# A two-layer decoder trunk on eight cores: own tokens in four pieces, ones multiplied first, lower bounds and the last logarithms in new places

## The chip, the cores and the metric

The kernel runs as one program on the eight cores of one Trainium2 chip. Every core works alone on its own two blocks of 128 tokens (and on all the earlier tokens that these two need); nothing is exchanged between cores. The metric is the device time of the slowest core in microseconds (us). The engines are TensorE (PE; PEld is its weight load), VectorE (DVE), ScalarE (ACT), GpSimd (POOL) and SyncE (SP, which issues all transfers here).

## What is computed

The reference, cut to what matters (one layer, 2048 tokens, width 1024, float32):

```python
h = rms_norm(x, norm1_w)
hq, hf, hi, hg, fq, fk, fv, ff = split(h @ w_in)      # seven groups of 512 columns, and 8 columns
# HGRN2: f = lb + (1 - lb) * sigmoid(hf); S_t = diag(f_t) S_{t-1} + (1 - f_t) i_t^T; o_t = S_t^T q_t
o_a = rms_norm(S^T hq, hgrn_norm_w) * silu(hg)        # 4 heads of 128
# forgetting attention: logit = norm(fq).norm(fk) + sum of log sigmoid(ff + bias), causal softmax
o_b = softmax(logit) @ fv                             # 8 heads of 64
x = x + concat(o_a, o_b) @ w_out
x = x + relu(rms_norm(x, norm2_w) @ w_up)**2 @ w_down
```

`lb` is a cumulative softmax over layers less its first row; with one layer it is computed and comes to zero.

## The kernel before

All large products are made of three matmuls: each operand is cut into a high part (`_hi`, float32r, made by ACT) and the rest (`_lo`, made by DVE), and hi*hi, hi*lo and lo*hi are added up in a PSUM bank (`three_pass`, L113 to L118). The weights come in groups of 512 columns: HQ, HG, FQ, HF0, FK, FV, HI, HF and then the output and feed-forward groups. A group is four pairs; a pair is two of the eight row blocks of 128 (`d`), 512 KB in one transfer. `load_group` (L229) issues a pair's transfer on SP, `cut_hi` (L238) makes its high part on ACT, `cut_lo` (L256) the rest on DVE.

The raw pairs pass through five places, taken in the order of `PAIR_ORDER` (L59). A transfer into a place waits until `cut_lo` is done with the pair that was there five pairs earlier (L233), and SP is in order, so DVE's progress sets when later weights start to come. The high and low parts have two places each (`SLOT`), HQ, FQ and FK in one, HG, HF0 and FV in the other: the first `cut_hi` of a group waits until PE has finished the group that was there (`wait_used`).

Two passes follow each other. The first pass (`first_pass`) begins with the core's own two blocks, n = 0 and 1 (OWN = 2): for every pair PE takes both blocks, 12 matmuls of 512 columns, in the order of `PAIR_ORDER`: HQ pairs 0, 1, HG pairs 0, 1, HQ 2, 3, HG 2, 3, then FQ, HF0, FK by group; FV follows, block by block in halves of 256 and 264 columns. The own blocks of x arrive in four transfers of 256 KB, each one block and half of its rows. Between the products stand small steps of PE: `turn(r)` transposes the normed queries or keys of a block and waits for `norm_heads` on DVE. A norm is a chain over engines: ACT squares the product (`square_heads`), DVE multiplies it by the weight and sums the squares (`weigh_heads`), POOL takes the roots (`rstd_of_heads`, three small instructions), DVE multiplies by them (`norm_heads`).

DVE's own order in that stretch (L991 to L1020) is written by hand: the two recurrence queries, `lower_bounds` (a reciprocal) and `lower_bounds_left` (three more instructions), the four low parts of HF0, `output_gate` twice, then the norms of FQ among the low parts of FK, then `low_turn`, the low parts of FV, `forget` and the norms of FK. DVE runs them strictly in that order, so one that waits holds all behind it.

After that the first pass goes through the other 14 blocks (`EARLIER` = 14), and ends with HI and the gate sums (`log_sigmoid` on ACT, `gate_sums` on DVE, `gate_products` on PE). The second pass goes through the 14 blocks again for the recurrence, step s = 0 to 13, with attention heads in between; at each step `high_logs` (ACT) and `low_logs` (POOL) cut the logarithms of the forget gates, and PE's `sums(s)` waits for both.

Of the kernel before, what the change touches and what calls it, by code (L numbers as in the profile page):

```python
# [25 lines left out]
P = 128  # L26
BANK = 512
# [31 lines left out]
PAIR_ORDER = [(g, k) for half in (range(PAIRS // 2), range(PAIRS // 2, PAIRS)) for g in (HQ, HG) for k in half]  # L59
# [40 lines left out]
PARTS = S // BANK  # L100

# [51 lines left out]
class Shared:  # L153


    def __init__(self, nc, ctx):
# [3 lines left out]
        def sem(name):  # L160
            return ctx.enter_context(nc.semaphore(name))
# [26 lines left out]
        self.w1_in, self.w1_ready = sem("w1_in"), sem("w1_ready")  # L188
        self.raw_in = [sem(f"raw_in{k}") for k in range(SLOTS)]
# [47 lines left out]

def cut_hi(nc, act, c, g, pairs=range(PAIRS)):  # L238
# [32 lines left out]
class Tiles:  # L271
# [16 lines left out]

    def load_first(self, sp, m, half):
        ds = self.HALVES[half]  # L290
        sp.dma_start(self.raw[:, m, ds], self.x[m][:, ds]).then_inc(self.first_in[OWN * half + m], 16)

    def load(self, sp, m):
        sp.wait_ge(self.lo_done, m + 1)
        sp.dma_start(self.raw[:, m % 2], self.x[m % TT]).then_inc(self.x_in[m % 2], 16)

    def part(self, m, half):

        return (self.ALL, m + 1 + OWN) if half is None else (self.HALVES[half], OWN * half + m + 1)

    def cut_hi(self, act, c, m, half=None):
        ds, count = self.part(m, half)
        if m < OWN:
            act.wait_ge(self.first_in[OWN * half + m], 16)
        else:
            act.wait_ge(self.x_in[m % 2], 16 * (m // 2))
# [6 lines left out]
        self.nc.scalar.copy(self.hi[:, m % 2, ds], self.raw[:, m % 2, ds]).then_inc(self.hi_done, 1)  # L313

    def cut_lo(self, dve, m, half=None):
        ds, count = self.part(m, half)
        dve.wait_ge(self.hi_done, count)
        self.nc.vector.tensor_tensor(self.lo[:, m % 2, ds], self.raw[:, m % 2, ds], self.hi[:, m % 2, ds].bitcast(F32),  # L318
                                     ALU.subtract).then_inc(self.lo_done, 1)

    def product(self, pe, c, out, g, m, first_use, ds=range(DT)):


        for d in ds:
            if d in (ds[0], DT // 2):
                pe.wait_ge(self.lo_done, m + 1 if m < OWN and d < DT // 2 else m + 1 + OWN)
# [5 lines left out]
            if d % 2 == 0:  # L332
                c.wait_hi(pe, g, d // 2)
# [9 lines left out]
    def product_halves(self, pe, c, outs, g, m, first_use, ds=range(DT)):  # L343


        for d in ds:
            if d in (ds[0], DT // 2):
                pe.wait_ge(self.lo_done, m + 1 if m < OWN and d < DT // 2 else m + 1 + OWN)
# [226 lines left out]
def first_pass(nc, c, ctx, block, tiles, arena, head_keys, inp, q_out, k_out, v_out, cum_out):  # L575
# [51 lines left out]
    def _(sp):  # L627
# [129 lines left out]
    def _(act):  # L757
# [36 lines left out]

        tiles.cut_hi(act, c, 0, 0)
        cut_hi(nc, act, c, HQ, (0,))
        tiles.cut_hi(act, c, 1, 0)
        cut_hi(nc, act, c, HQ, (1,))
        cut_hi(nc, act, c, HG, (0, 1))
        tiles.cut_hi(act, c, 0, 1)  # L800
        tiles.cut_hi(act, c, 1, 1)
        cut_hi(nc, act, c, HQ, (2, 3))
        cut_hi(nc, act, c, HG, (2, 3))
# [61 lines left out]
    def _(dve):  # L865
# [28 lines left out]
        def weigh_heads(g, n):  # L894
# [73 lines left out]
        for n in range(OWN):  # L968
            tiles.cut_lo(dve, n, 0)
            cut_lo(nc, dve, c, HQ, (n,))  # L970
        cut_lo(nc, dve, c, HG, (0, 1))
        for n in range(OWN):
            tiles.cut_lo(dve, n, 1)
        cut_lo(nc, dve, c, HQ, (2, 3))
        cut_lo(nc, dve, c, HG, (2, 3))
# [24 lines left out]
        weigh_heads(FQ, 1)  # L1000
        cut_lo(nc, dve, c, FK, (1,))
# [1105 lines left out]
```

## Time and profile before

| | |
|---|---|
| runs | 749.32, 752.57 and 812.97 us; median 752.57 |
| profiled execution | 749.09 us; span of its slowest core (core 1) 747.3 us |
| spans of the eight cores | 744.1 to 747.3 us |
| busy share of the span | PE 98%, PEld 85%, DVE 60%, ACT 53%, POOL 22% |
| HBM over the span | 160 GB/s |

Times in rows are us from the start of the span on core 1 if no core is named. In a timeline a row is: start, length, engine, line, operation, what it writes and reads, count, and in brackets the idle time of the engine ahead of it with what ended it. Matmuls overlap, so a matmul's price is the distance between starts, not its length.

### The profile page before, as it was taken

The numbers are of one execution on the slowest core, as the hardware profiler recorded it, in microseconds if no ns is written. First come the engines' busy times: TensorE is split into PE (matmuls) and PEld (weight loads), VectorE is DVE, ScalarE is ACT, GpSimd is POOL, SyncE is SP. The second block draws the span as 40 slices with busy tenths as digits, with TensorE's granted clock in tenths as the row PEclk, the third lists the DMA queues.
The fourth block names the chain that finished last, engine by engine and source line by source line (L and its number), as shares of the span: only waits on it lengthen the run. The fifth ranks groups of instructions, "written<-read, shape, count | busy, mean of one in ns | idle before, by whom it ended". The sixth has DMA issues, their size and how long they took to land.

```text
span 747.3 us, 11380 instructions; the slowest of 8 cores (744.1 to 747.3 us)
## 1 busy us (share of the span) xinstructions
PE 729.5 (98%) x4397; PEld 638.0 (85%) x4397; DVE 449.3 (60%) x720; ACT 397.2 (53%) x589; POOL 163.7 (22%) x201
## 2 busy tenths in 40 slices
PE   5999899999999999999999999999999999999998
PEld 4777799999989887888888888888889899988996
DVE  4797746766675584564645545466777666564531
ACT  4666544443433265765757575667544656454330
POOL 1012557525253302223131322132400000000000
PEclk9999999999999999999999999999999999999999
DMA  8976575453544396566608051625236577645511
GB/s 220 279 229 200 133 248 171 127 172 125 146 152 127 110 300 192 149 170 182 184 25 216 28 156 55 157 61 162 103 128 212 184 259 234 226 144 195 177 50 56
DMA packets 57829, 120.32 MB, mean 161 GB/s; under 512 B 4016, under 2 KB 32944, under 8 KB 55856
## 3 DMA queue, kind: packets, MB, share of 16 engines
q1 hardware_dynamic: 57776, 119.59, 53.2%
q8 instruction: 35, 0.57, 0.3%
q14 instruction: 18, 0.15, 0.1%
HBM read 104.83 MB, written 14.75 MB: 160 GB/s over the span
## 4 chain that ended last, share of the span: by engine, by line
PE 86%; DMA 5%; DVE 3%; POOL 2%; ACT 1%; issue 1%; SPq 1%; DVEq 0%; ACTq 0%; POOLq 0%
PE banks L116 19%; PE banks L118 19%; PE banks L117 19%; PE banks L1901 4%; PE banks L1900 4%; PE banks L1898 4%; PE banks L1799 3%; PE banks L1813 2%; DMA r_spare<-in_weights 2%; PE banks L535 2%; PE banks L1787 2%; PE banks L1766 2%; PE banks L1790 2%; DVE w_lo L266 1%; PE banks L1820 1%; DMA p_x_tok<-in_x_tok 1%
## 5 line engine op out<-in xcount | busy, mean ns | idle before, releaser
L116 PE MATMUL banks<-w_hi,x_hi 128*128 128x512 f32 (+1 forms) x632 | 225.4, 357 | 1.5 <-DVE w_lo L266 1.5
L118 PE MATMUL banks<-w_hi,x_lo 128*128 128x512 f32 (+1 forms) x632 | 221.3, 350 | 0.0
L117 PE MATMUL banks<-w_lo,x_hi 128*128 128x512 f32 (+1 forms) x632 | 221.1, 350 | 0.0
L116 PEld LDWEIGHTS banks<-w_hi,x_hi 128*128 128x128 f32 x632 | 119.3, 189 | 17.4 <-issue 1.6
L118 PEld LDWEIGHTS banks<-w_hi,x_lo 128*128 128x128 f32 x632 | 119.0, 188 | 17.1
L117 PEld LDWEIGHTS banks<-w_lo,x_hi 128*128 128x128 f32 x632 | 119.3, 189 | 15.3
L261 DVE TENSOR_TENSOR w_lo<-raw,w_hi 128x1024 fp32r<-128x1024 f32 x48 | 56.5, 1220 | 22.4 <-ACT w_hi L246 22.1
L246 ACT CAST w_hi<-raw 128x1024 fp32r<-128x1024 f32 x48 | 47.9, 1047 | 23.4 <-DMA raw<-in_weights 12.4
L313 ACT CAST x_hi<-x_raw 128x1024 fp32r<-128x1024 f32 (+1 forms) x34 | 33.9, 996 | 41.7 <-PE banks L118 36.0
L318 DVE TENSOR_TENSOR x_lo<-x_raw,x_hi 128x1024 fp32r<-128x1024 f32 (+1 forms) x34 | 46.5, 1368 | 8.0 <-ACT x_hi L313 7.9
L251 ACT ACTIVATE w_hi<-raw,w 128x512 fp32r<-128x512 f32 x56 | 36.8, 716 | 16.0 <-DMA raw<-in_weights 13.3
L1901 PE MATMUL banks<-a_ht_hi,w_lo 128*128 128x256 f32 x160 | 45.0, 281 | 0.0
L1900 PE MATMUL banks<-a_ht_lo,w_hi 128*128 128x256 f32 x160 | 45.0, 281 | 0.0
L1898 PE MATMUL banks<-a_ht_hi,w_hi 128*128 128x256 f32 x160 | 44.9, 280 | 0.0
L266 DVE SCALAR_TENSOR_TENSOR w_lo<-raw,w,w_hi 128x512 fp32r<-128x512 f32 x56 | 38.9, 746 | 9.4 <-ACT w_hi L251 9.4
L1306 POOL TENSOR_TENSOR a_kd<-a_key,a_kd 128x512 f32<-128x512 f32 x14 | 18.1, 1294 | 117.0 <-ACT a_kd L1356 117.0
L1543 DVE TENSOR_TENSOR a_pt_lo<-banks,a_pt_hi 128x512 fp32r<-128x512 f32 x48 | 30.8, 681 | 18.5 <-ACT a_pt_hi L1384 18.5
L1520 DVE TENSOR_SCALAR a_v<-banks,rstd 128x512 f32<-128x512 f32 x14 | 10.5, 750 | 50.0 <-PE banks L118 50.0
L1376 ACT ACTIVATE a_p<-a_p,a_low 128x2048 f32<-128x2048 f32 (+1 forms) x16 | 25.3, 1580 | 21.6 <-DVE a_low L1536 21.6
L767 ACT ACTIVATE p_work<-banks,rstd 128x512 f32<-128x512 f32 x18 | 12.4, 688 | 45.8 <-PE banks L118 29.5
L261 DVE TENSOR_TENSOR a_w_lo<-raw,a_w_hi 128x1024 fp32r<-128x1024 f32 x24 | 28.1, 1220 | 13.6 <-ACT a_w_hi L246 13.5
L901 DVE TENSOR_TENSOR p_normed<-banks,small 128x512 f32<-128x512 f32 x18 | 12.4, 689 | 38.9 <-ACT p_work L767 38.9
(248 smaller groups left out, 1614.1 us busy)
## 6 DMA issues: line engine op xcount, KB each, us to landing
raw<-in_weights SPq DMA_DIRECT2D x100, 512.0 KB, 5.6
x_raw<-in_x_t SPq DMA_DIRECT2D x30, 512.0 KB, 4.9
p_x_tok<-in_x_tok SPq DMA_DIRECT2D x16, 512.0 KB, 5.7
keys<-p_turned SPq DMA_DIRECT2D x16, 512.0 KB, 4.1
a_cb<-gate_sums SPq DMA_DIRECT2D x8, 1024.0 KB, 6.7
kst<-keys SPq DMA_DIRECT2D x14, 512.0 KB, 6.4
values<-p_v_stage SPq DMA_DIRECT2D x16, 256.0 KB, 3.3
a_v_raw<-values SPq DMA_DIRECT2D x4, 1024.0 KB, 10.3
```

Of the source, the lines that this page charges most:

```text
L116: nc.tensor.matmul(out, l_hi, r_hi, start=first, stop=False)
L117: nc.tensor.matmul(out, l_hi, r_lo, start=False, stop=False)
L118: return nc.tensor.matmul(out, l_lo, r_hi, start=False, stop=last)
L246: nc.scalar.copy(c.w_hi[SLOT[g]][:, 2 * k:2 * k + 2, 0:BANK], c.raw[slot]).then_inc(c.w_hi_done, 1)
L251: m = nc.scalar.activation(c.w_hi[SLOT[g]][:, d, 0:BANK], c.raw[slot][:, j], ACT.Copy, scale=c.w1[:, d:d + 1])
L261: nc.vector.tensor_tensor(c.w_lo[SLOT[g]][:, 2 * k:2 * k + 2, 0:BANK], raw, c.w_hi[SLOT[g]][:, 2 * k:2 * k + 2, 0:BANK].bitcast(F32), ALU. ...
L266: m = nc.vector.scalar_tensor_tensor(c.w_lo[SLOT[g]][:, d, 0:BANK], raw[:, j], c.w1[:, d:d + 1], c.w_hi[SLOT[g]][:, d, 0:BANK].bitcast(F32 ...
L313: self.nc.scalar.copy(self.hi[:, m % 2, ds], self.raw[:, m % 2, ds]).then_inc(self.hi_done, 1)
L318: self.nc.vector.tensor_tensor(self.lo[:, m % 2, ds], self.raw[:, m % 2, ds], self.hi[:, m % 2, ds].bitcast(F32), ALU.subtract).then_inc(s ...
L1898: nc.tensor.matmul(bank, c.w_hi[SLOT[g]][:, d, hid], ht_hi[:, d, :], start=d == 0 and k % 2 == 0, stop=False, skip_group_check=True)
L1900: nc.tensor.matmul(bank, c.w_hi[SLOT[g]][:, d, hid], ht_lo[:, d, :], start=False, stop=False, skip_group_check=True)
L1901: m = nc.tensor.matmul(bank, c.w_lo[SLOT[g]][:, d, hid], ht_hi[:, d, :], start=False, stop=d == DT - 1, skip_group_check=True)
```

## The change

- `PAIR_ORDER`: HQ and HG alternate pair by pair (HQ 0, HG 0, HQ 1, HG 1, ...).
- The own blocks of x come as a new input `x_own`, already laid out in four pieces: piece k holds both blocks and the two row blocks of pair k (256 KB). HQ's first pair comes in two transfers of 256 KB, with a semaphore each for arrival and for its first high part.
- `WARMING` = 24 float32 matmuls of a matrix of ones with itself stand ahead of everything on PE; they wait only for POOL's memset of `ones`, and their result in a PSUM bank is overwritten later.
- On DVE: the first two low parts of HF0 go ahead of `lower_bounds`, `lower_bounds_left` goes behind FK's second low part, FQ's first weigh and sum go ahead of the output gates (`sum_squares` is now apart from `weigh_heads`), FK's second weigh goes ahead of its first norm.
- On PE: `turn(TURNS)` goes behind the first half of block 1's FV product.
- At the end of the first pass `log_sigmoid` and `gate_sums` go ahead of HF's first pair.
- The low part of the last logarithms (s = 13) is made by DVE instead of POOL, and OUT0's third low part goes behind `low_mix(0)`.

```diff
-PAIR_ORDER = [(g, k) for half in (range(PAIRS // 2), range(PAIRS // 2, PAIRS)) for g in (HQ, HG) for k in half]
+PAIR_ORDER = [(g, k) for k in range(PAIRS) for g in (HQ, HG)]
+WARMING = 24
+def load_first_pair(sp, c, weights):
+    sp.dma_start(c.raw[0][:, 0], weights[HQ, :, 0, :]).then_inc(c.first_w_in, 16)
+    sp.dma_start(c.raw[0][:, 1], weights[HQ, :, 1, :]).then_inc(c.raw_in[0], 16)
+def cut_first_pair(nc, act, c):
+    act.wait_ge(c.w1_ready, 1)
+    for d, (landed, done) in enumerate(((c.first_w_in, c.first_w_hi), (c.raw_in[0], c.w_hi_done))):
+        act.wait_ge(landed, 16)
+        nc.scalar.activation(c.w_hi[SLOT[HQ]][:, d, 0:BANK], c.raw[0][:, d], ACT.Copy, scale=c.w1[:, d:d + 1]).then_inc(done, 1)
...
+        tiles.load_own(sp, 0)
+        load_first_pair(sp, c, inp["weights"])
+        load_group(sp, c, inp["weights"], HG, (0,))
+        for k in range(1, PAIRS):
+            tiles.load_own(sp, k)
+            load_group(sp, c, inp["weights"], HQ, (k,))
+            load_group(sp, c, inp["weights"], HG, (k,))
...
+        cut_lo(nc, dve, c, HF0, (0, 1))
         lower_bounds()
-        lower_bounds_left()
-        cut_lo(nc, dve, c, HF0)
+        cut_lo(nc, dve, c, HF0, (2, 3))
+        weigh_heads(FQ, 0)
+        sum_squares(FQ, 0)
         output_gate(0)
         output_gate(1)
-        weigh_heads(FQ, 0)
...
+        lower_bounds_left()
         norm_heads(FQ, 1)
...
         cut_lo(nc, dve, c, FV, (3,))
+        weigh_heads(FK, 1)
         norm_heads(FK, 0)
-        weigh_heads(FK, 1)
+        sum_squares(FK, 1)
...
+        gate_sums()
         cut_lo(nc, dve, c, HF, (0,))
         inputs(0)
-        gate_sums()
...
+        pe.wait_ge(c.pool_made, 4)
+        for _ in range(WARMING):
+            nc.tensor.matmul(turn_ps[:, 0, 0:P], c.ones[:], c.ones[:], start=True, stop=True)
...
+        job(FV, 1, range(DT // 2))
         turn(TURNS)
-        job(FV, 1, range(DT // 2))
...
-            if s < EARLIER:
+            if s < EARLIER - 1:
                 pool.wait_ge(lnf_hi_done, s + 1)
                 nc.gpsimd.tensor_tensor(lnf_lo[:, s % 2], lnf[:], lnf_hi[:, s % 2].bitcast(F32), ALU.subtract).then_inc(lnf_lo_done, 1)
...
-                    cut_lo(nc, dve, c, OUT0, (1, 2))
+                    cut_lo(nc, dve, c, OUT0, (1,))
+                    last_low_logs()
...
         low_mix(0)
+        cut_lo(nc, dve, c, OUT0, (2,))
```

DVE after the two recurrence queries, before the change (`small<-one_less` of L954 is the reciprocal, `w_lo` the low parts of HF0 in rows 27 to 29, `g_own` the output gates, `p_normed` and `p_qss` the weigh and the sum of FQ's block 0):

```order
22 L873 TENSOR_SCALAR r_q_tok<-banks,rstd 128x512 x2
23 L954 RECIPROCAL small<-one_less 128x512
24 L958 TENSOR_TENSOR one_less<-one_less,small 128x512
25 L960 TENSOR_TENSOR small<-one_less 128x512
26 L962 TENSOR_SCALAR one_less<-small 128x512
27 L266 SCALAR_TENSOR_TENSOR w_lo<-raw,w,w_hi 128x512 x4
28 L266 SCALAR_TENSOR_TENSOR w_lo<-r_spare,w,w_hi 128x512 x2
29 L266 SCALAR_TENSOR_TENSOR w_lo<-raw,w,w_hi 128x512 x2
30 L879 SCALAR_TENSOR_TENSOR g_own<-banks,rstd,p_sig 128x512
```

The same place on DVE in the changed kernel, where line numbers are those of the new file:

```order
24 L890 TENSOR_SCALAR r_q_tok<-banks,rstd 128x512 x2
25 L282 SCALAR_TENSOR_TENSOR w_lo<-raw,w,w_hi 128x512 x4
26 L976 RECIPROCAL small<-one_less 128x512
27 L282 SCALAR_TENSOR_TENSOR w_lo<-r_spare,w,w_hi 128x512 x2
28 L282 SCALAR_TENSOR_TENSOR w_lo<-raw,w,w_hi 128x512 x2
29 L919 TENSOR_TENSOR p_normed<-banks,small 128x512
30 L926 TENSOR_REDUCE p_qss<-p_work 128x8
31 L897 SCALAR_TENSOR_TENSOR g_own<-banks,rstd,p_sig 128x512
32 L900 TENSOR_TENSOR g_own<-g_own,small 128x512
```

The four instructions on the bounds have left the front of the row: the reciprocal stands between HF0's second and third pair, the other three further back (rows 40 to 42 of the new order), and FQ's weigh and sum stand ahead of the gates.

PE's first instructions, before the change and in the changed kernel (`banks` is PSUM, `ones` the matrix that POOL fills at the start):

```order
1 L334 MATMUL banks<-w_hi,x_hi 128x512
2 L335 MATMUL banks<-w_hi,x_lo 128x512
3 L334 MATMUL banks<-w_hi,x_hi 128x512
4 L335 MATMUL banks<-w_hi,x_lo 128x512
5 L339 MATMUL banks<-w_lo,x_hi 128x512 x2
```

```order
1 L1117 MATMUL banks<-ones 128x128 x24
2 L356 MATMUL banks<-w_hi,x_hi 128x512
3 L357 MATMUL banks<-w_hi,x_lo 128x512
4 L356 MATMUL banks<-w_hi,x_hi 128x512
5 L357 MATMUL banks<-w_hi,x_lo 128x512
```

The 24 matmuls of ones are put in front; what follows reads the same, only that its third pair of rows on is HG's and not HQ's second pair.

## Rows read from the trace of the kernel before

**Rows 1.** Spans of the cores: us, mean granted clock of the slowest.
```profile
core 1: 747.3 us, clock 0.999
```
**Rows 2.** Waits of PE, all of the span: total us, times, longest.
```profile
PE banks L334 <- ACT w_hi L251: 8.9, 1, 8.9
PE banks L1082 <- DVE p_normed L910: 1.7, 2, 0.9
...
PE banks L1747 <- POOL a_lnf_lo L1311: 1.1, 1, 1.1
```
**Rows 3.** Timeline of PE, the first products, HQ and HG to FQ.
```profile
10.34 0.63 PE L335 MATMUL banks<-w_hi,x_lo 128*128 128x512 f32 x1
...
10.77 1.05 PE L339 MATMUL banks<-w_lo,x_hi 128*128 128x512 f32 x2
...
12.80 0.39 PE L116 MATMUL banks<-w_hi,x_hi 128*128 128x512 f32 x1
...
13.03 0.39 PE L117 MATMUL banks<-w_lo,x_hi 128*128 128x512 f32 x1
...
30.68 0.40 PE L334 MATMUL banks<-w_hi,x_hi 128*128 128x512 f32 x1
...
33.48 0.40 PE L334 MATMUL banks<-w_hi,x_hi 128*128 128x512 f32 x1
```
**Rows 4.** Groups by line and shape, PE: count, busy us, mean ns, idle ahead.
```profile
L535 PE MATMUL banks<-r_ql,r_kl 128*128 128x128 f32 x112 | 13.8, 275 | 0.0
```
**Rows 5.** Timeline of POOL and ACT, the first 15 us.
```profile
1.22 0.20 POOL L702 MEMSET ones<- 128x128 f32 x1
...
5.28 0.62 ACT L313 CAST x_hi<-x_raw 128x512 fp32r<-128x512 f32 x1 [3.21 <-DMA x_raw<-in_x_t]
7.45 1.33 ACT L251 ACTIVATE w_hi<-raw,w 128x512 fp32r<-128x512 f32 x2 [1.55 <-DMA raw<-in_weights]
...
13.19 1.34 ACT L251 ACTIVATE w_hi<-raw,w 128x512 fp32r<-128x512 f32 x2 [1.33 <-DMA raw<-in_weights]
```
**Rows 6.** Timeline of DVE, 40 to 76 us.
```profile
40.01 3.34 DVE L954 RECIPROCAL small<-one_less 128x512 f32<-128x512 f32 x1
...
45.30 2.74 DVE L266 SCALAR_TENSOR_TENSOR w_lo<-raw,w,w_hi 128x512 fp32r<-128x512 f32 x4
...
50.61 0.74 DVE L879 SCALAR_TENSOR_TENSOR g_own<-banks,rstd,p_sig 128x512 f32<-128x512 f32 x1
...
53.98 0.68 DVE L904 TENSOR_REDUCE p_qss<-p_work 128x8 f32<-128x512 f32 x1
...
57.87 0.69 DVE L910 TENSOR_TENSOR p_normed<-p_normed,p_qrs 128x512 f32<-128x512 f32 x1 [1.89 <-POOL p_qrs L734]
...
63.58 1.41 DVE L266 SCALAR_TENSOR_TENSOR w_lo<-raw,w,w_hi 128x512 fp32r<-128x512 f32 x2
...
75.19 1.40 DVE L266 SCALAR_TENSOR_TENSOR w_lo<-raw,w,w_hi 128x512 fp32r<-128x512 f32 x2
```
**Rows 7.** Timeline of ACT, 39 to 73 us.
```profile
39.76 2.63 ACT L251 ACTIVATE w_hi<-raw,w 128x512 fp32r<-128x512 f32 x4 [0.84 <-DMA raw<-in_weights]
...
48.40 0.71 ACT L767 ACTIVATE p_work<-banks,rstd 128x512 f32<-128x512 f32 x1
...
71.39 1.34 ACT L251 ACTIVATE w_hi<-raw,w 128x512 fp32r<-128x512 f32 x2 [4.37 <-DMA raw<-in_weights]
```
**Rows 8.** Timeline of PE, FV's first product to the first transposed forget gate.
```profile
76.74 0.35 PE L116 MATMUL banks<-w_hi,x_hi 128*128 128x256 f32 x1 [1.46 <-DVE w_lo L266]
...
82.79 0.60 PE L432 MATMUL banks<-ident,r_f_tok 128*128 128x128 f32 x4
```
**Rows 9.** Timeline of DVE, POOL and PE at the last logarithms, 520 to 522 us.
```profile
520.00 2.34 DVE L261 TENSOR_TENSOR w_lo<-raw,w_hi 128x1024 fp32r<-128x1024 f32 x2
...
520.88 2.59 POOL L1311 TENSOR_TENSOR a_lnf_lo<-a_lnf,a_lnf_hi 128x512 fp32r<-128x512 f32 x1 [0.84 <-ACT a_lnf_hi L1371]
...
521.38 1.05 PE L1766 MATMUL banks<-a_v,a_kd 128*128 128x128 f32 x8
```

More of the change, by code:

```diff
@@ L287, in __init__, with load_own @@
         self.hi_done, self.lo_done = (sem(n) for n in ("hi_done", "lo_done"))
[L289 to L291 removed]
+    def load_own(self, sp, k):
+        sp.dma_start(self.raw_own[:, k], self.x_own[k]).then_inc(self.first_in[k], 16)
     def load(self, sp, m):
[L294 removed]
+        sp.wait_ge(self.lo_done, max(m + 1, PAIRS))
         sp.dma_start(self.raw[:, m % 2], self.x[m % TT]).then_inc(self.x_in[m % 2], 16)
[L297 to L299 removed]
@@ L301, in cut_hi, with cut_own_hi, cut_own_lo @@
[L301 to L306, printed above, removed]
+    def cut_own_hi(self, act, k):
+        act.wait_ge(self.first_in[k], 16)
+        self.nc.scalar.copy(self.hi[:, :, 2 * k:2 * k + 2], self.raw_own[:, k]).then_inc(self.hi_done, 1)
+    def cut_own_lo(self, dve, k):
+        dve.wait_ge(self.hi_done, k + 1)
+        self.nc.vector.tensor_tensor(self.lo[:, :, 2 * k:2 * k + 2], self.raw_own[:, k], self.hi[:, :, 2 * k:2 * k + 2].bitcast(F32),
+                                     ALU.subtract).then_inc(self.lo_done, 1)
@@ L307, in cut_hi @@
+    def cut_hi(self, act, c, m):
+        act.wait_ge(self.x_in[m % 2], 16 * (m // 2))
         if 2 <= m < TT + 2:
@@ L312, in cut_hi, with cut_lo, wait_cut @@
             act.wait_ge(c.i_ready, m - 2 - SECOND + 1)
[L313 to L318, printed above, removed]
-                                     ALU.subtract).then_inc(self.lo_done, 1)
+        self.nc.scalar.copy(self.hi[:, m % 2], self.raw[:, m % 2]).then_inc(self.hi_done, 1)
+    def cut_lo(self, dve, m):
+        dve.wait_ge(self.hi_done, m - OWN + PAIRS + 1)
+        self.nc.vector.tensor_tensor(self.lo[:, m % 2], self.raw[:, m % 2], self.hi[:, m % 2].bitcast(F32),
+                                     ALU.subtract).then_inc(self.lo_done, 1)
+    def wait_cut(self, pe, m, d, ds):
+        if m < OWN and d % 2 == 0:
+            pe.wait_ge(self.lo_done, d // 2 + 1)
+        elif m >= OWN and d == ds[0]:
+            pe.wait_ge(self.lo_done, m - OWN + PAIRS + 1)
     def product(self, pe, c, out, g, m, first_use, ds=range(DT)):
         for d in ds:
-            if d in (ds[0], DT // 2):
-                pe.wait_ge(self.lo_done, m + 1 if m < OWN and d < DT // 2 else m + 1 + OWN)
+            self.wait_cut(pe, m, d, ds)
             x_hi, x_lo = self.hi[:, m % 2, d, :], self.lo[:, m % 2, d, :]
@@ L331, in product @@
                 continue
-            if d % 2 == 0:
+            if g == HQ and d == 0:
+                pe.wait_ge(c.first_w_hi, 1)
+            elif d % 2 == 0 or g == HQ and d == 1:
                 c.wait_hi(pe, g, d // 2)
@@ L346, in product_halves @@
         for d in ds:
-            if d in (ds[0], DT // 2):
-                pe.wait_ge(self.lo_done, m + 1 if m < OWN and d < DT // 2 else m + 1 + OWN)
+            self.wait_cut(pe, m, d, ds)
             if first_use and d % 2 == 0:
@@ L793, in lower_bounds @@
             nc.scalar.activation(c.one_less[:], c.one_less[:], ACT.Exp).then_inc(lb_act, 1)
[L795 to L803, printed above, removed]
+        for k in range(PAIRS):
+            tiles.cut_own_hi(act, k)
+            if k == 0:
+                cut_first_pair(nc, act, c)
+            else:
+                cut_hi(nc, act, c, HQ, (k,))
+            cut_hi(nc, act, c, HG, (k,))
         cut_hi(nc, act, c, FQ)
@@ L967, in _ @@
         dve.wait_ge(c.w1_ready, 1)
[L968 to L975, printed above, removed]
+        for k in range(PAIRS):
+            tiles.cut_own_lo(dve, k)
+            cut_lo(nc, dve, c, HQ, (k,))
+            cut_lo(nc, dve, c, HG, (k,))
         dve.wait_ge(c.pool_made, 13)
@@ L2094 @@
         small[:, SMALL_AT["pad"]:] = pad.reshape(P, -1)
-        arrays.append({"x_t": x_t, "x_tok": x_tok, "small": small, **same})
+        x_own = np.ascontiguousarray(x_t[0:OWN].reshape(OWN, P, PAIRS, 2, P).transpose(2, 1, 0, 3, 4))
+        arrays.append({"x_t": x_t, "x_own": x_own, "x_tok": x_tok, "small": small, **same})
     nc = bacc.Bacc("TRN2", target_bir_lowering=False, num_devices=1, dynamic_dma_scratch_size=1024)
```

35 lines of the change are left out of this document (18 added, 17 removed).

## The prediction

> **What bounds the kernel now.** I read the spans of the cores first: core 1 is the slowest, 747.3 us, at a granted clock of 0.999 [rows 1]. Then the table with the busy shares: PE is busy 98% of the span, every other engine 85% or less. So PE sets the time, and a change can win only what PE waits. The list of PE's waits says how little that is: 8.9 us at the start, for the first high part of the weights, then pieces such as the two `turn`s on `p_normed` (1.7 in all) and the last logarithms (1.1) [rows 2]. The timelines of the first 83 us and around 520 us show where the pieces hang. Three things are to be seen there. The first products are 0.43 us apart and later ones 0.23 (10.34 to 10.77, 12.80 to 13.03) [rows 3], the two levels of 1.2 and 2.4 GHz: the clock rose near 12.6, about 3.7 us after PE's first matmul at 8.9. DVE works through the first norms late, and an instruction that is late there delays FV's last low part, for which PE waits 1.46 us at 76.74 [rows 6, 8]. And POOL's last `lnf_lo` ends at 523.47 (520.88 + 2.59) [rows 9].
>
> **The start.** POOL fills `ones` at 1.22 [rows 5], so PE can begin near 1.5. The trace has no multiplied ones at the start, only other float32 matmuls of 128x128: 112 records, 13.8 us, 0.12 each at the high level [rows 4]; two records belong to one float32 matmul, so 24 matmuls are 48 records. At the low level I scale by 0.43/0.23: 0.22 each. All fast they end at 7.5, all slow at 12.1. If the clock rises 3.7 us after their start as it did before [rows 3], 17 records are done at 5.2 and the other 31 end near 9.0; I take that, since nothing else is known to raise it sooner. The first product's data do not come later: x (0.25 MB) is cast at 5.28 and 0.75 MB had landed by 7.45 [rows 5], 0.23 MB a microsecond, so the first 0.25 MB of weights are there near 6.3 and cut by 7.0. So the first product starts at 9.0, where it started before, but at 0.23 a matmul.
>
> Alternating HQ and HG brings later weights sooner into need. From 7.45 (0.75 MB) and 13.19 (2.0 MB issued) [rows 5] the transfers land 0.22 MB a microsecond. HG's first pair (1.25 MB) lands at 9.7, its high part is ready at 11.1 and its low at 12.5, ahead of PE. HQ's second pair (2.0 MB) lands at 13.2, its low part is ready at 15.9, and PE wants it at 15.5: 0.4 us of wait, and some 0.2 later. Eight pairs of 2.80 [rows 3] are 22.4, so FQ starts at 9.0 + 22.4 + 0.6 = 32.0 instead of 33.48.
>
> **The chain on DVE.** Before, after the queries at 40.01: reciprocal 3.34, the three left of the bounds 1.95 (to 45.30), four low parts 5.31 (to 50.61, 1.33 each), gates and weigh 3.37 (to 53.98), sum 0.68, FK's first low, then 1.89 of wait for POOL's roots, which stand 3.2 us after the sum (57.87 less 54.66) [rows 6]. Now, with the same lengths, a weigh taken as 0.6:
>
> - HF0's first high part ends 1.32 after 39.76 (two of them take 2.63) [rows 7], at 41.1. Two low parts end at 43.7, the reciprocal at 47.1, two more low parts at 49.7, weigh and sum of FQ0 at 51.0.
> - Gates (3.37 less 0.6 = 2.8) to 53.8, FK's first low to 55.1. The roots were ready at 54.2, so the 1.89 are gone; norm of FQ0 (0.69) to 55.8, weigh and sum of FQ1 to 57.1, FK's second low to 58.4.
> - The three left of the bounds (1.95) now fill the second wait for roots, to 60.3, when these are ready; norm of FQ1 to 61.0. FK's third low starts at about 60.9 instead of 63.58: 2.7 earlier.
>
> FV's last transfer goes out when DVE has freed its place, behind FK's third low part (five pairs earlier in the order). ACT waited 4.37 us for it and cut it at 71.39 [rows 7]; it comes 2.7 earlier too, so FV's last low part moves from 75.19 to 72.5 and ends at 73.9. ACT's square of FQ0 at 48.40 [rows 7] is in time for a sum at 50.3.
>
> **PE up to the forget gate.** Before, from FQ's start to the wait at FV's last quarter it was 76.74 less 1.46 less 33.48 = 41.8. HF0's first low part, now 42.4 instead of 46.6, takes one wait of 0.7 away; the first `turn` finds its norm at 55.8 with PE there at 55.3, so of the 1.7 in the two waits about 0.7 goes: 40.4 remain, and PE comes at 72.4. It resumes at 74.0 with the low part, 2.7 earlier [rows 8]. So all that the start wins ends as slack of 1.6 us here. Then: before, from 76.74 to the transposed gate at 82.79 it was 6.05, of which FV's last quarter and half of a block are 4.3 (by columns, 2.80 x 1.5) and the turn of the keys itself some 0.6 (as four transposes, [rows 8]); so `turn(TURNS)` waited about 1.2. Behind half a block of work it doesn't. Gain at 82.79: 2.7 + 1.2 = 3.9, I take 4.0 with the small wait behind it. From there on no edit touches the order until the gate sums; these wait for nothing on core 1, so this part is 0.
>
> **The last logarithms.** PE waited 1.1 us [rows 2]. On DVE the subtraction stands behind one low part of OUT0 (520.00 + 1.17) and takes about 0.7, as a norm of the same size does [rows 6]: ready at 521.9, before PE is done with the step (8 matmuls from 521.38, and then the wait to 523.5) [rows 9]. The 1.1 goes; but DVE comes 0.7 later to the scores behind it, and I give back 0.4. Net 0.7, bounds 0 and 1.1. POOL's 2.59 is itself of interest, because DVE ran two low parts (520.00 to 522.34) beside it. The Trainium skill (SBUF — State Buffer, section "SBUF: two separate sides") says that a DVE instruction with two SBUF inputs and a GpSimd one that reads SBUF exclude each other for a whole instruction; the row agrees, as POOL's would have run about 1.1 us from 522.34. By that rule moving it costs DVE less than POOL held back; the sum above is the same with or without it.
>
> **Sum.** 747.3 - 4.0 - 0.7 = 742.6 for core 1's span. The profiled execution took 749.09, that is 1.8 more than the span, so **744.4 us**. Cores that start nearer 744 win similar pieces, so I keep core 1 as the slowest. 749.09 lies 3.5 under the median of the runs shown (752.57) and next to the lowest (749.32); repeats of one kernel thus differ by 3.3. Own range: with the last logarithms at their bounds and the DVE chain 0.9 later (every roots-wait still open) or 1.0 earlier, 742.4 to 746.0.
>
> **Rivals.**
>
> 1. POOL's roots are held up. They now run beside the gates' second multiplies and FK's low part, and one or two of those (0.7 each) may hold each small root back. For it: POOL's 2.59 [rows 9]. Against it: before, the roots ran beside a low part of FK too, and took 3.2. Each norm is then 0.6 later at most once, since 54.2 + 1.4 = 55.6 against 55.1: FV's low part is late by 0.5, and 744.9. Chance 0.10. (This is what the Trainium skill's rule on the shared port, same page and section, would do here.)
> 2. The ones do not raise the clock. They end at 12.1, the first products still run at 0.43, FQ starts at 12.1 + 22.4 + 1.7 + 0.3 = 36.5 (eight products at 0.2 more each), and PE reaches FV's last quarter at 36.5 + 40.4 = 76.9, 2.9 after its low part: 747.3. Against it: the same engine with 0.43 products raised it after 3.7 us [rows 3]. Chance 0.10.
> 3. Slower than before: HF0's first weights come late. Until now their high part (41.1) was needed only at 45.30; now the whole chain of DVE, with FV's last transfer at its end, hangs on it directly, and each microsecond of delay is one of the end. ACT waited 0.84 for this very transfer [rows 7], and the alternation of HQ and HG moves what lies before it. Late by 1 to 4.6 it is 745 to 749, chance 0.10; above 4.7 (a high part after 45.8) the kernel is slower than 749.09, chance 0.05.
> 4. More than forecast: a further wait behind 82.79 goes as well, and the time is 741 to 742.4. Chance 0.04.
>
> **How the numbers follow.** Forecast 0.61; rivals 0.10, 0.10, 0.15 (0.10 and 0.05) and 0.04. The time is that of the likeliest, 744.4. Forecast and rival 1 lie below 746.0; rival 2 reaches 747.3, and a repeat may lie 3.3 above: 749.2 is the upper end, which leaves out little but rival 3's last part. The lower end is 741.5, just under the forecast's. Two per cent, about what a measurement of this kernel can tell from no change, is 15 us. Faster by that would need 734, and PE's waits in all, the start among them, would have to vanish: 0.01. Slower by it would need rival 3 with 15 us of delay, or a place that I have not seen: 0.03. Within 2%: 0.96.
>
> **What would show it.** Right: own products from about 9.0 at once 0.23 apart; FQ at 32; DVE's third low part of FK near 60.9 and no wait of `p_normed` for roots; PE back at FV at 74.0; the transposed gate at 78.8; no wait of PE for `lnf_lo`. Wrong: products 0.43 apart behind the ones; a low part of HF0 on DVE that waits for ACT far beyond 41; a new wait among HQ and HG of more than 2 us; the gain at 79 given back before 520.

## The result, and the profile after

The changed kernel takes 744.81 us (median of 5 runs, 744.15 to 747.82), the kernel before 749.81 us beside it: ratio 0.9939 with an interval of 0.992 to 0.9959, or 4.6 us less. The profiled execution took 745.57 us, 1.7 more than the span of its slowest core. In a few executions some cores ran long stretches at a granted clock of 0.81; the comparisons leave these out, and where they concern an experiment it is said there.

The forecast of 744.4 us is met, but by another core and partly by other terms, whose errors nearly cancel. That is luck as much as reading. The spans of the cores in the changed kernel:

```profile
core 0: 741.3 us, clock 1.000
core 1: 739.9 us, clock 0.999
core 2: 740.1 us, clock 1.000
core 3: 742.3 us, clock 0.999
core 4: 742.0 us, clock 1.000
core 5: 739.8 us, clock 1.000
core 6: 743.9 us, clock 0.998
core 7: 740.6 us, clock 1.000
```

Core 1, on which the sum was made [rows 1], gained 7.4 us; core 6 is now the slowest, and gained 0.4 over its own 744.3. The cores are four pairs of neighbours (0 and 1, 2 and 3, ...), and in most pairs one core is near 740 and the other 2 to 3 us longer. Which of the two it is changes from run to run. That they come in pairs is no chance: in 40 executions of the kernel before, the two cores of a pair ended within 1 us of each other in 2 of 160 cases, neighbours of different pairs in 34 of 160. So below two numbers stand for a kernel: the mean over its executions of the faster and of the slower core of a pair. Before they are 744.2 and 747.3, after 740.2 and 742.6.

Where the time went on the slowest core is read from PE's waits on core 6 (total us, times, longest), the answer to [rows 2]:

```profile
PE banks L117 <- DVE w_lo L282: 2.1, 1, 2.1
PE banks L1117 <- POOL eps_fd L723: 1.5, 1, 1.5
PE banks L1848 <- DVE a_pt_lo L1570: 0.3, 1, 0.3
PE banks L361 <- DVE w_lo L282: 0.2, 1, 0.2
```

The waits for `w_hi` (8.9), the turns and `lnf_lo` are gone; what is left is FV's last low part (2.1). On core 1 that wait is absent altogether. The start, from PE's timeline on core 6, answers to [rows 3]:

```profile
1.48 8.33 PE L1117 MATMUL banks<-ones 128*128 128x128 f32 x48 [1.48 <-POOL eps_fd L723]
9.56 0.48 PE L356 MATMUL banks<-w_hi,x_hi 128*128 128x512 f32 x1
9.88 0.39 PE L357 MATMUL banks<-w_hi,x_lo 128*128 128x512 f32 x1
10.11 0.39 PE L356 MATMUL banks<-w_hi,x_hi 128*128 128x512 f32 x1
10.34 0.40 PE L357 MATMUL banks<-w_hi,x_lo 128*128 128x512 f32 x1
10.91 0.73 PE L361 MATMUL banks<-w_lo,x_hi 128*128 128x512 f32 x2 [0.17 <-DVE w_lo L282]
...
32.47 0.40 PE L356 MATMUL banks<-w_hi,x_hi 128*128 128x512 f32 x1
```

The 48 records of ones end near 9.5, and the first own products come 0.23 apart, not 0.43. The last row is FQ's first product. The chain on DVE of the same core, which answers to [rows 6]:

```profile
41.26 2.74 DVE L282 SCALAR_TENSOR_TENSOR w_lo<-raw,w,w_hi 128x512 fp32r<-128x512 f32 x4 [1.49 <-ACT w_hi L267]
43.91 3.35 DVE L976 RECIPROCAL small<-one_less 128x512 f32<-128x512 f32 x1
...
50.33 0.67 DVE L926 TENSOR_REDUCE p_qss<-p_work 128x8 f32<-128x512 f32 x1
...
55.03 0.68 DVE L932 TENSOR_TENSOR p_normed<-p_normed,p_qrs 128x512 f32<-128x512 f32 x1
...
60.74 0.69 DVE L932 TENSOR_TENSOR p_normed<-p_normed,p_qrs 128x512 f32<-128x512 f32 x1 [0.72 <-POOL p_qrs L753]
61.35 1.41 DVE L282 SCALAR_TENSOR_TENSOR w_lo<-raw,w,w_hi 128x512 fp32r<-128x512 f32 x2
...
73.01 1.40 DVE L282 SCALAR_TENSOR_TENSOR w_lo<-raw,w,w_hi 128x512 fp32r<-128x512 f32 x2
```

FK's third low part starts at 61.35 instead of 63.58, FV's last one at 73.01 instead of 75.19. Where core 6 parts from core 1 is ACT's cut of FV's last pair, here on core 1 and then on core 6:

```profile
64.84 1.34 ACT L267 ACTIVATE w_hi<-raw,w 128x512 fp32r<-128x512 f32 x2 [1.61 <-DMA raw<-in_weights]
...
69.21 1.34 ACT L267 ACTIVATE w_hi<-raw,w 128x512 fp32r<-128x512 f32 x2 [5.25 <-DMA raw<-in_weights]
```

Its transfer goes out when FK's third low part has ended (61.2 on core 1, 62.7 on core 6). It is cut 3.6 us later on the one and 6.5 us later on the other. All eight cores fall into these two kinds, one of each in every pair: 3.6 to 3.7 us on cores 1, 2, 5 and 7, 6.3 to 6.5 on cores 0, 3, 4 and 6. In the kernel before it was 3.6 to 4.0 and 5.7 to 6.4. On cores 0, 3 and 4 PE waits 0.6 to 1.4 us for it, and loses another 0.3 to 0.6 us against core 5 near 105 us; on cores 3 and 4 the keys near 287 add 0.4 to 0.5.

### The profile page after: what moved, and what is told of

It is laid out like the page before. It is cut to its first block, busy times and chain, and to the rows that moved or that the text cites. A ratio compares the mean times of both kernels' runs of the same rounds, so it can differ in the third digit from the quotient of the medians.

```text
span 743.9 us, 11493 instructions; the slowest of 8 cores (739.8 to 743.9 us)
## 1 busy us (share of the span) xinstructions
PE 736.4 (99%) x4445; PEld 646.6 (87%) x4445; DVE 449.4 (60%) x721; ACT 397.1 (53%) x589; POOL 162.2 (22%) x200
## 4 chain that ended last, share of the span: by engine, by line
PE 89%; DMA 4%; DVE 4%; SPq 1%; issue 1%; ACT 1%; POOL 0%; DVEq 0%
PE banks L117 20%; PE banks L119 19%; PE banks L118 19%; PE banks L1936 4%; PE banks L1935 4%; PE banks L1933 4%; PE banks L1834 3%; DMA raw<-in_weights 3%; PE banks L1848 2%; DVE w_lo L282 2%; PE banks L556 2%; PE banks L1822 2%; PE banks L1825 2%; PE banks L1855 2%; PE banks L1801 2%; DMA r_spare<-in_weights 2%
## 5 line engine op out<-in xcount | busy, mean ns | idle before, releaser
L328 ACT CAST x_hi<-x_raw 128x1024 fp32r<-128x1024 f32 x30 | 31.4, 1047 | 37.2 <-PE banks L119 36.5
L332 DVE TENSOR_TENSOR x_lo<-x_raw,x_hi 128x1024 fp32r<-128x1024 f32 x30 | 43.8, 1461 | 4.7 <-ACT x_hi L328 4.7
L267 ACT ACTIVATE w_hi<-raw,w 128x512 fp32r<-128x512 f32 x54 | 35.4, 716 | 15.6 <-DMA raw<-in_weights 9.3
```

The lines of the kernel that those rows point to most:

```text
L267: m = nc.scalar.activation(c.w_hi[SLOT[g]][:, d, 0:BANK], c.raw[slot][:, j], ACT.Copy, scale=c.w1[:, d:d + 1])
L328: self.nc.scalar.copy(self.hi[:, m % 2], self.raw[:, m % 2]).then_inc(self.hi_done, 1)
L332: self.nc.vector.tensor_tensor(self.lo[:, m % 2], self.raw[:, m % 2], self.hi[:, m % 2].bitcast(F32), ALU.subtract).then_inc(self.lo_done, 1)
```

## The experiments

All are edits of the changed kernel, except `chain_only`. The last two columns are the mean spans of the faster and the slower core of a pair:

| kernel | time against before (95%) | faster core | slower core |
|---|---|---|---|
| before | 1 | 744.2 | 747.3 |
| changed | 0.9939 (0.992 to 0.9959) | 740.2 | 742.6 |
| no_ones | 0.9963 (0.9946 to 0.9979) | 741.6 | 744.8 |
| chain_only | 0.9967 (0.995 to 0.9985) | 742.4 | 745.4 |
| old_logs | 0.9935 (0.9917 to 0.9954) | 741.1 | 743.7 |
| old_gates | 0.9933 (0.991 to 0.9955) | 740.2 | 742.5 |
| chain_no_ones | 1.0003 (0.9985 to 1.0022) | 744.7 | 747.8 |
| chain_hf0 | 0.9984 (0.997 to 0.9999) | 744.3 | 746.4 |
| one_first | 0.9933 (0.9912 to 0.9953) | 740.4 | 743.0 |
| early_fv | 0.9933 (0.991 to 0.9957) | 740.3 | 742.6 |
| late_hi | 0.9938 (0.9913 to 0.9962) | 740.1 | 742.4 |
| early_late | 0.9962 (0.9949 to 0.9976) | 740.8 | 743.6 |

The two means of the kernel before are 743.9 to 744.5 and 747.1 to 747.5 in the three groups of executions that the runs stand beside. So a difference of half a microsecond in this table says little by itself.

**What the start is worth.** Without the ones:

```diff
-WARMING = 24
+WARMING = 0
```

> The changed kernel without the 24 multiplied ones (their result is read by nobody). In the changed kernel the best cores span 739.8 us and the slowest 743.9, where PE waits 2.3 us for FV's last low part. Theory 1: on the slowest core the start is slack before that wait, so the time stays within 1 us of the changed kernel; the best cores, which have no such wait, lose what the eight products at the low clock cost, 1.7 us less the 0.9 that PE waits for HQ's first low part anyway: 740.5 to 741.6. Theory 2: the gain of the change is that of the start, and it all comes back: the slowest core and the best ones both lose 1.5 us or more. Theory 3: the ones do nothing, since the first weights are cut only at 8.1: best cores still 739.8.

PE's timeline on its core 1, the first products:

```profile
9.26 0.76 PE L356 MATMUL banks<-w_hi,x_hi 128*128 128x512 f32 x1 [9.26 <-ACT w_hi L251]
9.82 0.63 PE L357 MATMUL banks<-w_hi,x_lo 128*128 128x512 f32 x1
10.25 0.63 PE L356 MATMUL banks<-w_hi,x_hi 128*128 128x512 f32 x1
10.68 0.63 PE L357 MATMUL banks<-w_hi,x_lo 128*128 128x512 f32 x1
```

They are 0.43 apart again, the level of 1.2 GHz, until 14.4. FQ starts at 33.2 to 35.4 on the eight cores, 34.0 in the mean, against 32.7 with the ones. Before the change it was 34.0 too: without the ones the alternation, the pieces of x and the split first pair together move FQ's start by nothing. (No run has the ones with the old order of transfers.)

The faster cores lose 1.4 us, as theory 1 had it. The slower ones lose 2.2, against theory 1; that everything comes back, as theory 2 has it, holds for neither, since the change brought 4.0 and 4.7. Some of the start was slack at FV: PE waits there 0.6 us on three cores of `no_ones`, in the changed kernel 0.6 to 2.1 on four. But the same three cores wait 1.2 us for a bank near 107, where the changed kernel waits 0.3 at most.

**What the chain is worth.** `old_chain` puts DVE's order and the turn back in the changed kernel:

```diff
-        cut_lo(nc, dve, c, HF0, (0, 1))
         lower_bounds()
-        cut_lo(nc, dve, c, HF0, (2, 3))
-        weigh_heads(FQ, 0)
-        sum_squares(FQ, 0)
+        lower_bounds_left()
+        cut_lo(nc, dve, c, HF0)
         output_gate(0)
         output_gate(1)
+        weigh_heads(FQ, 0)
+        sum_squares(FQ, 0)
...
-        job(FV, 1, range(DT // 2))
         turn(TURNS)
+        job(FV, 1, range(DT // 2))
```

> The changed kernel with DVE's order of before (bounds first, gates ahead of FQ's weigh) and turn(TURNS) in its old place; start, gate sums and last logarithms stay new. Theory 1: FV's last low part is late again by 2.7 us and the turn waits again by about 1: the slowest core loses 3 to 4 us, the time is near 748, and PE's wait at FV is 3 us or more on all cores. Theory 2 (the start made the gain): it loses at most 1.5 us.

The time was 765.32 us (1.0203), but no execution had all cores at full clock: four to eight of them had a mean granted clock of 0.961 and spans of 760 and more. So the ratio is no price of the chain, and it was run again:

> old_chain once more, on another call. Theory A: the granted clock of 0.81 from 51 to 205 us belongs to this order of work (full speed from the ones on, then 1.36 us of nothing at 45.6): it is there again on half the cores or more in nearly all executions, time about 765. Theory B: it was a passing condition of that chip: times of 748 to 750 at clock 1.0, as chain_no_ones and chain_hf0 had.

Here four of five executions had one pair of cores at 0.961, and one had none: 749.11 us. Pairs at full clock have 744.0 and 746.2, 3.8 and 3.6 more than the changed kernel. PE's waits on core 1 of that clean execution:

```profile
PE banks L361 <- DVE w_lo L282: 1.9, 2, 1.2
PE banks L1105 <- DVE p_normed L932: 1.7, 2, 0.9
...
PE banks L117 <- DVE w_lo L282: 1.2, 1, 1.2
```

The turns (1.7) and FV's last low part (1.2) are waited for again, and so is HF0's first low part (1.2, where the kernel before had 0.5 on this core). The faster cores, which hardly wait for FV (0.3 at most), lose as much as the slower ones, so "a wait of 3 us or more on all cores" was wrong: the loss lies in the turns and in HF0's low part. `chain_only` is the other way round, the kernel before with nothing but DVE's new order and the turn's new place:

> The kernel before with only DVE's new order and turn(TURNS) in its new place. Theory 1: PE reaches FV's last quarter at 33.5 + 40.4 = 73.9, the low part is there at about 74: nearly the whole 4.0 us of the slowest core come from this alone, time 744.9 to 746, and the best cores come from 744.1 to about 742. Theory 2: it gains at most 1.5 us, time 748 or more.

It gave 748.38 us, 0.9967, about 2.5 us; the two kinds of core gained 1.8 and 1.9. That lies between the theories: less than nearly the whole 4.0, more than 1.5. On core 7 PE waits 0.4 for FV, 0.7 for a bank that `weigh_heads` frees late, and 0.9 for keys of the second pass:

```profile
PE banks L1797 <- DMA kst<-keys: 0.9, 1, 0.9
PE banks L116 <- DVE p_normed L901: 0.7, 1, 0.7
...
PE banks L116 <- DVE w_lo L266: 0.4, 1, 0.4
```

So the chain is worth 1.9 us on the old start and 3.6 to 3.8 on the new one; on the old chain the new start and the new logarithms together gave only 0.2 on the faster cores and 1.1 on the slower ones (744.0 and 746.2). Two half-way kernels show where it would go:

> As old_chain (the changed kernel with DVE's order and turn(TURNS) of before), and without the 24 ones, whose result nobody reads. In old_chain PE stands 1.36 us at 45.6, for HF0's first low part, on every core, and on six of eight cores the granted clock then falls to 0.81 from 51.5 to some 205 us; the time was 765. Theory A: the hole is the cause, because after it the pairs of cores start again together. Without the ones PE comes about 1.5 us later and the hole is 0 to 0.6 us, as in the kernel before (0.5 to 0.7 there): clock 1.0 on all cores, time 748 to 750. Theory B: something else in the order of before causes it: again 0.961 on several cores and about 765.

The second, `chain_hf0`, against `old_chain`:

```diff
-        lower_bounds()
+        cut_lo(nc, dve, c, HF0, (0, 1))
+        lower_bounds()
         lower_bounds_left()
-        cut_lo(nc, dve, c, HF0)
+        cut_lo(nc, dve, c, HF0, (2, 3))
```

> As old_chain, ones kept, but HF0's first two low parts go ahead of the bounds, so that the hole at 45.6 goes; all the rest of DVE's order is that of before. Theory A (the hole makes the clock fall): clock 1.0 on all cores, time 746 to 749, since FV's last low part is still late. Theory B (the ones make it fall): clock 0.961 again on several cores, about 765. If A, the new place of HF0's low parts is what lets the ones stand.

`chain_no_ones` is the kernel before within its interval. The gap at HF0's low part did not shrink (1.36 us longer than its usual step on all cores), so that expectation failed, and an earlier PE is not what makes the gap: FQ starts at 34.0 in the mean in both kernels. The rows put it down to the alternation. ACT's first cut of FQ waits until PE has finished HQ, and HQ now ends one pair (2.80 us) ahead of FQ instead of two. This cut on core 1 of the kernel before, where FQ starts at 33.48, and of `chain_no_ones`, where FQ starts at 34.08:

```profile
28.14 1.34 ACT L251 ACTIVATE w_hi<-raw,w 128x512 fp32r<-128x512 f32 x2 [2.70 <-issue]
...
31.53 1.34 ACT L267 ACTIVATE w_hi<-raw,w 128x512 fp32r<-128x512 f32 x2 [7.54 <-issue]
```

It stands 5.34 us ahead of FQ's start in the one and 2.55 in the other. DVE's low parts of FQ, the queries and the bounds come behind it: the reciprocal begins 7.2 us after FQ's start on every core, before the change 4.4 to 6.5. On this reading the old chain fits the old order of HQ and HG only, and part of what the new chain is worth on the new start makes good what the alternation costs.

In `chain_hf0` the gap is gone, and PE waits for the first turn instead, 2.4 us on all cores up to 58.4 to 58.8; on core 2:

```profile
PE banks L1106 <- DVE p_normed L932: 3.0, 2, 2.4
```

A gap closed ahead moved to the next norm in the chain. Both kernels ran at 1.0 in most executions (7 and 8 of 9), so neither the gap alone nor the ones alone bring the lower clock as often as `old_chain` has it.

**The last logarithms and the gate sums.** In `old_logs` POOL makes the last low part and OUT0's third low part stands in its old place; in `old_gates` `log_sigmoid` and `gate_sums` stand behind HF's first pair.

```diff
-            if s < EARLIER - 1:
+            if s < EARLIER:
                 pool.wait_ge(lnf_hi_done, s + 1)
...
-                    cut_lo(nc, dve, c, OUT0, (1,))
-                    last_low_logs()
+                    cut_lo(nc, dve, c, OUT0, (1, 2))
```

> The changed kernel with the last logarithms' low part back on POOL and OUT0's third low part back in its place. Theory 1: PE's wait of 1.25 us is back, less 0.3 to 0.5 that the new place costs at the scores behind it: every core 0.7 to 1.0 us longer, best cores near 740.6. Rival: DVE's later low part of OUT0 eats the gain, and every core stays within 0.2 us.

> The changed kernel with log_sigmoid and gate_sums in the places of before, behind HF's first pair. Theory 1 (from cores 4 and 7 of the kernel before, where PE waited 0.4 us at gate_products, and the others, where it didn't): 0.4 us back on some cores, none on others, the time within 0.5 us of the changed kernel. Rival: the gates now come earlier against PE everywhere, and it costs 0.5 us or more on all cores.

With POOL's, the two kinds of core are 0.9 and 1.1 us longer, and PE's wait of 1.1 us is back on all eight; the times themselves can't tell it (0.9935 against 0.9939). The timeline of the changed kernel, core 6, shows the new order, which answers to [rows 9]:

```profile
517.51 1.20 DVE L277 TENSOR_TENSOR w_lo<-raw,w_hi 128x1024 fp32r<-128x1024 f32 x1
...
518.64 0.67 DVE L1595 TENSOR_TENSOR a_lnf_lo<-a_lnf,a_lnf_hi 128x512 fp32r<-128x512 f32 x1
...
518.90 1.05 PE L1801 MATMUL banks<-a_v,a_kd 128*128 128x128 f32 x8
...
519.70 0.48 PE L1782 MATMUL banks<-a_lnf_hi,carry_r 128*128 128x512 f32 x1
```

The low part is ready at 519.3, 0.4 before PE wants it. The gate sums' old place costs nothing that shows: 740.2 and 742.5.

**The slower core of a pair.** `early_fv` lets FV's last transfer go out sooner:

```diff
-        cut_lo(nc, dve, c, FK, (1,))
-        lower_bounds_left()
+        cut_lo(nc, dve, c, FK, (1, 2, 3))
         norm_heads(FQ, 1)
-        cut_lo(nc, dve, c, FK, (2, 3))
+        lower_bounds_left()
```

> The changed kernel with FK's third and fourth low part ahead of FQ's second norm, and the three left instructions of the bounds behind that norm. FV's last transfer waits for FK's third low part, which then starts near 56.7 instead of 59.9 on core 1: the transfer goes out 3.2 us earlier. Theory 1 (the slowest core waits for this transfer): PE's wait at FV's last quarter (0.7 to 2.3 us on cores 0, 3, 4, 6 of the changed kernel) goes or falls under 0.5, the slowest core gains 1 to 2 us, time 742 to 744. Rival: the transfers only collide elsewhere (the x of the next blocks, PE's wait near 105), and the time stays within 1 us.

PE's wait at FV is gone on all eight cores, and the slower cores still have 742.6. On core 5 the wait is now for a bank, behind a late token-major x (PE, then ACT):

```profile
106.51 0.50 PE L117 MATMUL banks<-w_hi,x_hi 128*128 128x512 f32 x1 [1.05 <-DVE p_normed L919]
```

```profile
101.03 1.06 ACT L780 ACTIVATE p_x_tok<-p_x_tok 128x1024 f32<-128x1024 f32 x1 [10.78 <-DMA p_x_tok<-in_x_tok]
```

That transfer stands in the queue behind HI's four pairs, so HI was spread over four blocks, alone and together with the other edit:

```diff
-        load_group(sp, c, inp["weights"], HI)
         for n in range(OWN, LAST):
             tiles.load(sp, n + 2)
             load_tokens(n + 2)
+            if n < OWN + PAIRS:
+                load_group(sp, c, inp["weights"], HI, (n - OWN,))
```

> The changed kernel with HI's four pairs issued one per block, nothing else. Theory 1: the wait near 105 (0.2 to 0.5 us in the changed kernel's profile) goes, those at FV (0.7 to 2.3) stay: the slower cores gain 0.3 or less, time within 0.7 us of the changed kernel. Rival: HI's late transfer is missed at the end of the pass, PE waits there and all cores lose.

> early_fv and in addition HI's four pairs (2 MB, issued together at 82 to 86 us, first needed behind the last of the 14 blocks) issued one per block, each behind x and the token-major x of a block. In early_fv the wait at FV is gone on all cores, but one core of most pairs then waits 0.8 to 1.3 us near 105: ACT waits 11 us for the token-major x of a block, which stands in the queue behind HI, its squares are late, and with them the weighed keys that free PE's bank. Theory 1: two late transfers share the slack of the slower core, so both must go; with both gone the slower core of a pair falls from 742.6 to 741 or less and the time to 742 to 743.5. Rival: the slower core waits at a third place again (keys near 287) for all of it, time 744.5 to 745.5.

`late_hi` went as theory 1 had it: no wait near 105, FV's still there on three cores (0.4 to 1.0), time unchanged. `early_late` fell to the rival, and further: both waits are gone, and PE of core 4 waits 2.1 us at HF's first product (it starts at 275.28) and 1.3 us for keys:

```profile
PE banks L356 <- issue: 2.1, 1, 2.1
...
PE banks L1822 <- DMA kst<-keys: 1.3, 1, 1.3
```

ACT waits there for HF's weights and for x. In every one of these kernels one core of a pair still ends 2 to 3 us after the other. In the traces most of that hangs on late transfers (not all: on core 6 of `late_hi` the granted clock is 0.50 from 13 to 15 us), and taking away the place where it is lost moved the loss to the next place. No version clearly beat the changed kernel.

**The split first pair.** `one_first` brings HQ's first pair in one transfer:

```diff
-    sp.dma_start(c.raw[0][:, 0], weights[HQ, :, 0, :]).then_inc(c.first_w_in, 16)
-    sp.dma_start(c.raw[0][:, 1], weights[HQ, :, 1, :]).then_inc(c.raw_in[0], 16)
+    sp.dma_start(c.raw[0], weights[HQ, :, 0:2, :]).then_inc(c.raw_in[0], 16)
...
-    for d, (landed, done) in enumerate(((c.first_w_in, c.first_w_hi), (c.raw_in[0], c.w_hi_done))):
+    for d, (landed, done) in enumerate(((c.raw_in[0], c.first_w_hi), (c.raw_in[0], c.w_hi_done))):
```

> The changed kernel with HQ's first pair in one transfer of 512 KB as before instead of two of 256 KB (both high parts then wait for it). In the changed kernel both halves are cut from 8.1 on, in the kernel before the whole pair from 7.45. Theory 1: the two short-rowed transfers are the slower way, the cut starts near 7.5 and PE's wait of 0.7 to 0.9 us for HQ's first low part shrinks by 0.5: best cores 739.3. Theory 2: what fills the first 8 us is the queue, not the form: the cut starts at 8.0 or later, best cores 739.8 or more.

ACT begins the cut at 8.45 to 9.15 on the eight cores, in the changed kernel at 7.94 to 8.79: the split is worth some 0.5 us of the cut, and theory 2 holds. The time shows nothing of it.

## Why the prediction came out right, and which steps did not

- **The ones and the clock.** Right: own products begin at 8.97 to 9.66 on the eight cores and are 0.23 to 0.35 apart, but for the wait below. Rival 2 falls; without the ones the 0.43 are back. The moment was partly luck: the ones go from 0.21 to 0.11 us apart at 5.2, as forecast, on core 1, but between 4.6 and 7.2 over the eight cores. The granted clock in the trace reads 1.00 all through the start, so the level is read there from the spacing; where the trace reads 0.50 (core 2 of `chain_hf0`, 61 to 63 us) such products are 0.43 apart too.
- **The first weights.** Wrong by 1.6 us or more: "there near 6.3 and cut by 7.0". The cut begins at 7.94 to 8.79, later than before the change (7.15 to 8.49). I had put one arrival rate through two points [rows 5] and gone back with it to the first 0.25 MB, where less arrives per microsecond (on core 6 x's first piece is cast at 4.26, and the next 0.25 MB are cut at 8.07). PE therefore waited up to 0.7 us for HQ's first low part, and not for its second pair. The sum of both errors at FQ is small: 32.0 predicted, 32.35 to 33.24 measured.
- **DVE's chain.** Right on the core for which the assumptions held (core 6; on the others HF0's first low part begins at 39.6 to 40.5): HF0's first low part 41.1 (measured 41.26), FQ's sum done 51.0 (51.0), its norm 55.1 (55.03), FK's third low part 60.9 (61.35), FV's last low part 72.5 (73.01), PE back at 74.0 (74.56).
- **"All that the start wins ends as slack of 1.6 us here."** This step failed. I took DVE's chain, and with it the arrival of FV's weights, as fixed moments (39.76 and 40.01). They are not: with the alternation DVE's first query starts 5.8 us after FQ does, on all eight cores of the changed kernel and of `no_ones` alike, and FK's third low part, behind which FV's last transfer goes out, 27.3 after FQ on 13 of these 16. So an earlier FQ brings the transfer earlier too. On half the cores there is no wait at FV at all; on the others `no_ones` loses 2.2 us, much of it behind FV.
- **The term of 4.0.** In the profiled executions the transposed gate comes at 81.2 before and at 78.0 after, in the mean of the eight cores: 3.2 us, not 4.0. The chain alone gave about 1.9 us on both kinds of core, 2.5 in the time. It is worth 3.6 to 3.8 only with the new start, where the old chain waits 1.2 us for HF0's low part on every core. The missing part of the 4.0 is what the start brought, 1.4 to 2.2 us by `no_ones`. The two errors nearly cancelled, by luck. A smaller one lies in the two waits of 1.7 [rows 2]: I took them for two turns ahead of FV, but the second is `turn(TURNS)` itself, whose wait I had put at 1.2:

```profile
79.21 0.66 PE L1082 MATMUL banks<-ident,p_normed 128*128 128x128 f32 x4 [0.80 <-DVE p_normed L910]
```

- **The last logarithms.** Mechanism right, size 0.7 predicted and 0.9 to 1.1 measured: the 0.4 given back at the scores hardly appeared.
- **Gate sums.** Right at 0.
- **The own range.** Its lower end does not come out of its terms: 744.4 less 0.4 (the last logarithms at 1.1) less 1.0 is 743.0, not 742.4.
- **Rival 1.** It did happen, at the second norm only. POOL's roots on core 6, first norm and second:

```profile
51.37 1.65 POOL L751 TENSOR_TENSOR p_qrs<-p_qrs,neg_half 128x8 f32<-128x8 f32 x1
...
57.70 2.63 POOL L751 TENSOR_TENSOR p_qrs<-p_qrs,neg_half 128x8 f32<-128x8 f32 x1
```

  The second ran beside FK's low part and the bounds' instructions on DVE, took 1.0 longer (before both took 2.03), and DVE waited 0.72 for it. `early_fv` separates the two: there the bounds stand behind the norm, and the same instruction beside low parts alone takes 2.02 to 2.03 on all eight cores; here core 6:

```profile
57.24 2.03 POOL L751 TENSOR_TENSOR p_qrs<-p_qrs,neg_half 128x8 f32<-128x8 f32 x1
```

  So moving the bounds into that wait lengthened the wait by 0.6 us. The Trainium skill (SBUF — State Buffer, section "SBUF: two separate sides") has a GpSimd instruction that reads SBUF and a DVE instruction with two SBUF inputs exclude each other. The rows agree in direction; that the port is the cause is not shown.
- **The gate at 78.8.** Core 1 has it at 77.03, core 6 at 80.93. Core 6 resumed at 74.56, near the forecast, and then ran slowly, which no step had (last section).
- **Rival 3** did not come; HF0's first low part was at 41.26 on the slowest core.

## What to carry to other kernels

A wait for a transfer is no fixed deadline when the program's own progress issues the transfer: here time won ahead of it was not lost in it, and removing the wait moved it to the next transfer. A new order of products also moves the moment at which a buffer comes free, and with it every engine behind that buffer: see what a chain is tied to before taking its times over. Two edits that each fill a gap have to be costed together: the new start (with the logarithms) brought 0.2 to 1.1 us alone and the chain 1.9, and together they brought 4.0 to 4.7. And a sum made on the slowest core of one execution holds for a kind of core (here, the slower of a pair), not for that core.

## What had not been expected

A wait can cost more than its length. On core 6 PE stood still from 72.44 to 74.56, and the granted clock then fell to 0.50, the level of 1.2 GHz (stretches in us, the clock behind POOL's busy time):

```profile
74.00:76.00 2.00, 1.44 (x10) 1.47 (x11) 1.02 (x2) 0.00 (x0) 1.92 (x2) 0.86 0.04 8
76.00:78.00 2.00, 2.00 (x11) 2.00 (x11) 1.71 (x3) 1.05 (x1) 2.00 (x3) 0.50 0.00 0
78.00:80.00 2.00, 2.00 (x15) 2.00 (x14) 1.97 (x4) 0.00 (x0) 1.84 (x3) 0.78 0.00 0
```

Fifteen matmuls of FV from 75.50 to 78.75 took 0.22 us each instead of 0.12, 1.5 us more. With the wait of 2.1 that is 3.6, as much as parts core 6 from core 7 (3.3 us). Core 3, which waited 1.4 us at the same place, kept a clock of 1.00 behind it. Length alone does not decide it: in `chain_hf0` PE stands 2.4 us at the first turn on all eight cores, and the clock behind it falls to 0.50 on cores 0, 2, 3 and 7 and stays at 1.00 on the other four. Behind 2.2 us on core 4 of `old_logs` (at 107) it fell, behind 2.1 us on core 4 of `early_late` (at 275) it did not. Why is open.

That one core of nearly every pair ends 2 to 3 us after the other stands in the table above for every kernel. The Trainium skill (HBM Reference, "Specifications (TRN2)") says that the two cores of a pair share the bandwidth of their memory; the pairs in the spans agree, but no run here took one core's transfers away, so the cause is open.

In `old_chain` and its repeat the clock of whole pairs fell to 0.81 from about 51 us on until after 200 us; on core 0 PE had stood 1.2 us up to 47.17. That order of work had a lowered clock on some cores in nine of ten executions, and the kernel before in 6 of 46. The reason is open too.
